# Token rows in token order, gathered by computed slot tokens, in a routed expert layer

### What does this kernel compute?

```python
lg = (t @ w_router_group) + b_router_group            # t: [288, 1024], normalized
grp_1h = one_hot(top_k(lg, 1), N_GROUPS)
le_sel = sum(le * grp_1h[:, :, None], axis=1)         # the chosen group's 4 logits
top_v, top_i = top_k(le_sel, 2)
comb = p_grp * grp_1h * within                        # weight of each token at each expert
for gidx in range(N_GROUPS):
    a = einsum('td,edf->tef', t, w_exp_gate[e0:e1])
    u = einsum('td,edf->tef', t, w_exp_up[e0:e1])
    out = out + einsum('tef,efd->td', silu(a) * u * comb[:, gidx, :, None], w_exp_down[e0:e1])
x = x + out                                           # then a final rmsnorm
```

### Which lines change?

`moe_in` gets 288 rows in token order, one for each token; three plain writes fill it, and neither the zeroing nor the scatter is left. For pairs 1 to 7 the token number in each slot is computed: VectorE builds a one-hot table of a pair (`slot_table`), TensorE multiplies it with a column of token numbers less 4096 (`slot_tokens`, three tiles), VectorE adds 4096 and writes an integer, and GpSimd gathers the pair's 128 rows by these; an empty slot's number is 4096, out of bounds, and its row is not read. Pair 0 of group 0 keeps its one-hot product. In group 0 `turn_slots(1)` moves ahead of the second expert and `turn_slots(0)` of group 1 behind the fourth.

```diff
+    t[:, C_TID:C_TID + 3] = np.arange(128)[:, None] + 128 * np.arange(3) - NONE
...
-    xrows = nc.dram_tensor("moe_in", (E * SLOTS, D), F32, kind="Internal").ap()
+    tok = ctx.enter_context(nc.sbuf_tensor("tok", [128, E // 2], mybir.dt.uint32))
+    xrows = nc.dram_tensor("moe_in", (T, D), F32, kind="Internal").ap()
...
-    FIRST_PAIRS = 2
-    pick = [route[:, 768:768 + 6 * SLOTS].rearrange("p (t n) -> p t n", t=3),
-            place(UNIT + D, 128, 3, 2 * SLOTS)[0]][0:FIRST_PAIRS]
+    TOK_BANK, TOKS = 3, E // 2
+    table = [route[:, 768:768 + 6 * SLOTS].rearrange("p (t n) -> p t n", t=3), place(UNIT + D, 128, 3, 2 * SLOTS)[0]]
+    all_rank, p = place(UNIT + D + 2 * T, 128, 3, E)
...
-        for pr_ in range(2):
-            for hf in range(2):
-                use(("pick", pr_, hf), (6, 7, 3, 4)[2 * pr_ + hf])
+        for hf in range(2):
+            use(("pick", hf), 6 + hf)
+        count[TOK_BANK] += TOKS - 1
         for b in range(8):
             g_base[b] = count[b]
 
-        def pick_rows(pr_):
+        def slot_tokens(q, p):
+
+            pe.wait_ge(sg("table"), TOKS * p + (q + 1))
+            pe.wait_ge(free[TOK_BANK], tok_order(q, p))
+            for t, (t0, n) in enumerate(TILES):
+                ins = pe.matmul(PS[:, TOK_BANK, 0:1], table[q % 2][0:n, t, :], cst[0:n, C_TID + t:C_TID + t + 1],
+                                start=(t == 0), stop=(t == 2))
+            ins.then_inc(full[TOK_BANK], 1)
+
+        def pick_rows():
 
             pe.wait_ge(sg("h2p"), 3)
-            pe.wait_ge(sg("pick"), pr_ + 1)
+            pe.wait_ge(sg("table"), 1)
             for hf in range(2):
                 for t, (t0, n) in enumerate(TILES):
-                    ins = pe.matmul(bank_of(("pick", pr_, hf)), pick[pr_][0:n, t, :],
-                                    h2p[0:n, t, 512 * hf:512 * hf + 512], start=(t == 0), stop=(t == 2))
-                ins.then_inc(full[uses[("pick", pr_, hf)][0]], 1)
+                    ins = pe.matmul(bank_of(("pick", hf)), table[0][0:n, t, :], h2p[0:n, t, 512 * hf:512 * hf + 512],
+                                    start=(t == 0), stop=(t == 2))
+                ins.then_inc(full[6 + hf], 1)
+                if hf == 0:
+                    slot_tokens(1, 0)
...
         def turn_slots(pr_, p, g):
 
-            picked = g == 0 and isinstance(p, int)
-            if not picked:
-                pe.wait_ge(*((sg(f"xg{pr_}"), 16 * (3 * p + g)) if g else (sg(f"xf{pr_}"), 16 * p)))
+            if not picked(pr_, p, g):
+                pe.wait_ge(*rows_landed(pr_, p, g))
             for hf in range(2):
-                if picked:
-                    pe.wait_ge(*taken(("pick", pr_, hf)))
+                if picked(pr_, p, g):
+                    pe.wait_ge(*taken(("pick", hf)))
                 pe.wait_ge(*gtaken("xT", 2 * pr_ + hf, p, g))
                 o = gbank("xT", 2 * pr_ + hf)
...
-            if g == 0 and isinstance(p, int):
-                pick_rows(0)
+            first = g == 0 and isinstance(p, int)
+            if first:
+                pick_rows()
             if g == 0:
                 turn_slots(0, p, 0)
             for e in range(EG):
                 gate_up(e, p, g)
-                if e == 0 and g == 0 and isinstance(p, int):
-                    pick_rows(1)
-                if e == 1 and g == 0:
+                if e == 0 and g == 0:
                     turn_slots(1, p, 0)
-                if e == 1 and g < G - 1:
-                    turn_slots(0, p, g + 1)
+                if e == 1:
+                    if first:
+                        slot_tokens(2, 0)
+                        slot_tokens(3, 0)
+                    else:
+                        turn_slots(0, p, g + 1)
                 if e == 2:
                     turn_act(0, p, g)
                     turn_act(1, p, g)
-                if e == 3 and g < G - 1:
+                    if first:
+                        slot_tokens(4, 0)
+                        slot_tokens(5, 0)
+                if e == 3:
+                    if first:
+                        turn_slots(0, p, g + 1)
+                        slot_tokens(6, 0)
+                        slot_tokens(7, 0)
                     turn_slots(1, p, g + 1)
             turn_act(2, p, g)
...
-            if q == NPAIR - 1:
-                sp.wait_ge(sg("x_out"), 96 * (p + 1))
-                for pr_ in range(FIRST_PAIRS if first else 0, 2):
-                    sp.dma_start(xg[pr_], pair_rows(xrows, pr_, 0)).then_inc(sg(f"xf{pr_}"), 16)
...
-            if unit_no["gout"] <= n < unit_no["gout"] + 2:
-                r = 512 * (n - unit_no["gout"])
-                sp.dma_start(xrows[r:r + 512, :].rearrange("(p c) n -> p c n", p=128), bc(zrow, 128, 4, D)) \
-                    .then_inc(sg("zeroed"), 16)
...
-        def scatter_rows():
-            for t, (t0, n) in enumerate(TILES):
-                for k in range(2):
-                    pool.indirect_dma_start(xrows, bass.IndirectOffsetOnAxis(sid[0:n, 2 * t + k:2 * t + k + 1], 0),
-                                            h2p[0:n, t, :], None, bounds_check=E * SLOTS - 1, oob_is_err=False) \
-                        .then_inc(sg("x_out"), 16)
-
...
         def read_slots(pr_, p, g):
+
+            q = 2 * g + pr_
+            pool.wait_ge(*tok_moved(q, p))
             waited(p)
-            pool.dma_start(xg[pr_], pair_rows(xrows, pr_, g)).then_inc(sg(f"xg{pr_}"), 16)
+            pool.indirect_dma_start(xg[pr_], None, xrows, bass.IndirectOffsetOnAxis(tok[:, q:q + 1], 0),
+                                    bounds_check=T - 1, oob_is_err=False).then_inc(sg(f"xg{pr_}"), 16)
 
         def slots_group(p, g):
             if g == 0:
-                pool.wait_ge(sg("x_out"), 96 * (p + 1))
+                for pr_ in range(2):
+                    if not picked(pr_, p, 0):
+                        read_slots(pr_, p, 0)
                 for pr_ in range(2):
                     pool.wait_ge(*gfilled("xT", 2 * pr_ + 1, p, 0))
                     read_slots(pr_, p, 1)
...
-        pool.wait_ge(sg("zeroed"), 32)
-        pool.wait_ge(sg("h2p"), 3)
-        pool.wait_ge(sg("sid"), 1)
-        scatter_rows()
+        for i, t in enumerate((0, 2, 1)):
+            t0, n = TILES[t]
+            pool.wait_ge(sg("h2p"), i + 1)
+            pool.dma_start(xrows[t0:t0 + n, :], h2p[0:n, t, :]).then_inc(sg("x_out"), 16)
+        pool.wait_ge(sg("x_out"), 48)
...
-        def picked_out(pr_):
-
-            for hf in range(2):
-                copy_out(("pick", pr_, hf), xg[pr_][:, 512 * hf:512 * hf + 512], bank_of(("pick", pr_, hf)))
-
-        picked_out(0)
+        for hf in range(2):
+            copy_out(("pick", hf), xg[0][:, 512 * hf:512 * hf + 512], bank_of(("pick", hf)))
...
+        dstep(ts(all_rank, msk, 0.0, NONE, ALU.is_equal, ALU.mult))
+
+        def slot_table(q, p):
+
+            if q == 2 and isinstance(p, int):
+                dve.wait_ge(*filled(("pick", 1)))
+            elif q >= 2:
+                dve.wait_ge(*tok_filled(q - 2, p))
+            tt(table[q % 2].rearrange("p t (e j) -> p t e j", e=2),
+               bc(cst[:, C_IOTA:C_IOTA + SLOTS].unsqueeze(1).unsqueeze(1), 128, 3, 2, SLOTS),
+               bc(all_rank[:, :, 2 * q:2 * q + 2].unsqueeze(3), 128, 3, 2, SLOTS), ALU.is_equal) \
+                .then_inc(sg("table"), 1)
+
+        def slot_tokens(q, p):
+
+            dve.wait_ge(*tok_filled(q, p))
+            ts(tok[:, q:q + 1], PS[:, TOK_BANK, 0:1], NONE, None, ALU.add).then_inc(free[TOK_BANK], 1)
 
...
         dve.wait_ge(*filled("rank"))
         for t, (t0, n) in enumerate(TILES):
-            ins = tt(first_rank[0:n, t, :], bank_of("rank")[0:n, E * t:E * t + 2 * FIRST_PAIRS], not_in[0:n, t, :], ALU.add)
+            ins = tt(all_rank[0:n, t, :], bank_of("rank")[0:n, E * t:E * t + E], all_rank[0:n, t, :], ALU.add)
         dstep(ins)
-        for pr_ in range(FIRST_PAIRS):
-            tt(pick[pr_].rearrange("p t (e j) -> p t e j", e=2),
-               bc(cst[:, C_IOTA:C_IOTA + SLOTS].unsqueeze(1).unsqueeze(1), 128, 3, 2, SLOTS),
-               bc(first_rank[:, :, 2 * pr_:2 * pr_ + 2].unsqueeze(3), 128, 3, 2, SLOTS), ALU.is_equal) \
-                .then_inc(sg("pick"), 1)
+        slot_table(0, 0)
+        slot_table(1, 0)
...
         pass_weights(dstep)
+        slot_tokens(1, 0)
...
                 for e in range(EG):
                     ins = ts(last_w[t][0:n, SLOTS * e:SLOTS * e + SLOTS], cst[0:n, C_IOTA:C_IOTA + SLOTS],
-                             last_rank[0:n, t, e:e + 1], last_cmb[0:n, t, e:e + 1], ALU.is_equal, ALU.mult)
+                             all_rank[0:n, t, E - EG + e:E - EG + e + 1], last_cmb[0:n, t, e:e + 1], ALU.is_equal, ALU.mult)
...
                 if isinstance(p, int):
                     dve.wait_ge(sg("tail_out"), 32)
                 slots_out(0, p, 0)
+                if isinstance(p, int):
+                    slot_table(2, 0)
+                    slot_table(3, 0)
             if g == 1:
```

(79 more changed lines are left out.)

### What did one profiled run look like?

The page is one execution under the profiler, slowest core; times in us unless marked ns, Lnnn a source line. Parts: engine busy times, 40 slices in busy tenths (PEclk is TensorE's granted clock), DMA queues, the critical chain, the costliest instruction groups (busy, mean ns, idle before and its releaser), DMA issues.

```text
span 761.1 us, 10734 instructions
## 1 busy us (share of the span) xinstructions
PE 707.0 (93%) x4452; PEld 415.6 (55%) x4452; DVE 274.3 (36%) x733; ACT 164.4 (22%) x377; POOL 61.2 (8%) x91
## 2 busy tenths in 40 slices
PE   6999999999999999999999999999998977868984
PEld 3544557777656777777777775543333323323331
DVE  1250122585865651573254352251222101100335
ACT  3221222321455312321222102221101000100014
POOL 3010200010330000000010020030000000000110
PEclk9999999999999999999999999999999989999998
DMA  9983700870598520043144569577999999999981
GB/s 267 348 295 111 222 2 1 295 269 3 162 399 326 167 96 17 1 168 115 51 142 149 201 222 372 219 316 279 428 428 424 420 431 426 421 430 398 428 328 66
DMA packets 44346, 187.27 MB, mean 246 GB/s; under 512 B 5234, under 2 KB 5479, under 8 KB 36100
## 3 DMA queue, kind: packets, MB, share of 16 engines
q1 hardware_dynamic: 34944, 155.52, 52.4%
q0 software_dynamic: 9200, 30.80, 12.2%
q10 hardware_dynamic: 148, 0.20, 0.1%
HBM read 174.43 MB, written 16.83 MB: 251 GB/s over the span
## 4 chain that ended last, share of the span: by engine, by line
PE 77%; DMA 13%; DVE 5%; issue 3%; ACT 1%; POOL 1%; SPq 0%; DVEq 0%; POOLq 0%; ACTq 0%
PE PS L673 13%; PE PS L1021 13%; PE PS L1438 10%; DMA ring<-in_w_exp_down 8%; PE PS L1033 6%; PE PS L768 5%; PE PS L1494 5%; DMA arena<-in_cache_mem_k 2%; PE PS L795 2%; PE PS L684 2%; PE PS L659 2%; PE PS L1320 2%; DMA hT<-moe_out,sid 1%; PE PS L754 1%; PE PS L1470 1%
## 5 line engine op out<-in xcount | busy, mean ns | idle before, releaser
L1438 PE MATMUL PS<-ring,arena 128*64 128x512 f32 x416 | 96.7, 620 | 14.3 <-issue 14.3
L1021 PE MATMUL PS<-hT,ring 128*128 128x288 f32 x384 | 102.1, 414 | 0.0
L1804 ACT ACTIVATE arena<-PS 128x512 f32<-128x512 f32 (+7 forms) x128 | 51.1, 422 | 181.4 <-PE PS L673 50.2
L1021 PEld LDWEIGHTS PS<-hT,ring 128*128 128x128 f32 x384 | 70.1, 190 | 19.6 <-issue 1.5
L1438 PEld LDWEIGHTS PS<-ring,arena 128*64 128x64 f32 x416 | 34.1, 142 | 71.7 <-issue 71.6
L673 PE MATMUL PS<-ring,hT 128*128 128x512 f32 x160 | 70.3, 596 | 0.0
L1804 ACT ACTIVATE brT<-PS 128x256 f32<-128x256 f32 (+4 forms) x37 | 15.7, 424 | 197.0 <-PE PS L1438 150.2
L1033 PE MATMUL PS<-brT,ring 128*128 128x288 f32 x192 | 50.5, 412 | 0.3 <-DVE arena L2604 0.3
L768 PE MATMUL PS<-hT,ring 128*128 128x288 f32 x192 | 49.5, 411 | 1.3 <-DVE small L2370 1.3
L673 PEld LDWEIGHTS PS<-ring,hT 128*128 128x128 f32 x160 | 29.9, 190 | 37.3 <-issue 37.3
L3016 DVE SCALAR_TENSOR_TENSOR brT<-brT,PS 128x256 f32<-128x256 f32 x16 | 6.7, 420 | 107.7 <-ACT brT L1804 107.6
(11 more groups left out here) (396 smaller groups left out, 862.6 us busy)
## 6 DMA issues: line engine op xcount, KB each, us to landing
ring<-in_w_in SPq DMA_DIRECT2D x15, 2048.0 KB, 13.4
ring<-in_w_exp_gate SPq DMA_DIRECT2D x13, 2048.0 KB, 26.6
ring<-in_w_exp_up SPq DMA_DIRECT2D x13, 2048.0 KB, 31.2
ring<-in_w_exp_down SPq DMA_DIRECT2D x8, 2048.0 KB, 26.4
arena<-in_w_exp_down SPq DMA_DIRECT2D x4, 2048.0 KB, 32.0
arena<-in_w_exp_gate SPq DMA_DIRECT2D x3, 2048.0 KB, 17.3
arena<-in_w_exp_up SPq DMA_DIRECT2D x3, 2048.0 KB, 22.2
moe_in<-in_table SPq DMA_DIRECT2D x2, 2048.0 KB, 24.5
```

The costliest lines, as they stand in the source:

```text
L1021: ins = pe.matmul(PS[:, b, 0:T], w[:, 512 * k + 128 * (c % 4):512 * k + 128 * (c % 4) + 128], hT[:, k, :], start=(k == 0), stop=(k == KD - 1))
L1438: ins = pe.matmul(o[64 * hf:64 * hf + 64, :], hg[:, k, 64 * e:64 * e + 64], w[:, :, 512 * k + 256 * hf:512 * k + 256 * hf + 256], start=(k ...
L1804: return act.activation(o, i, f, **kw)
```

### What were the times without the change?

| | |
|---|---|
| median of 3 runs | 766.33 us (763.8 to 766.83) |
| span of the profiled execution | 761.1 us |
| TensorE matmul busy | 707.0 us, 93% |
| VectorE, ScalarE, GpSimd busy | 274.3, 164.4, 61.2 us |
| DMA moved | 187.27 MB, mean 246 GB/s |
| device memory written | 16.83 MB |
| share of the chain that ended last | TensorE 77%, DMA 13%, VectorE 5%, issue 3% |

### What happened to the run time?

Faster: a run takes 0.59% less time than it did.

Twelve runs of each kernel: 760.83 us (756.54 to 764.04) against 766.05 us (761.19 to 767.42), ratio 0.9941, 95% interval 0.9922 to 0.9961. The change makes the kernel about 5 us faster.

A forecast was written before the change was run, and what follows sets the result against it. TensorE's order of work was taken to bound the stage up to 530 us, full DMA from there to 720; 3.7 + 2 + 0.5 = 6.2 us, cut to 5.3 for group 0's later end, gave 761.0 us, range 755.5 to 767.

The forecast's parts named there:

- That the full DMA stretch sets the end: From 530 to 720 us DMA is full (1.01 busy, 421 GB/s); when that starts and what it carries set the end.
- The earlier release: Group 0's second expert releases its weight slot 3.7 us earlier, since pair 1's 6.0 us one-hot product leaves its path.
- Fewer bytes: In the full DMA stretch, gathers of occupied slots move 1.8 instead of 2.6 MB, 2 us less.
- No clearing: Zeroing ran while DMA was full from 200 to 240 us, TensorE idle only 2.8 us there; dropping it gains 0.5 us.
- the strongest rival: Gain is 4 MB less while DMA is full, 200 to 240 us; clearing put back costs 4 to 5 us; no chance given.
- The loss at the end of group 0: Group 0 ends 2 us later on TensorE, losing part of the 6.2 us sum, so 5.3 is taken.
- The way to slower: Small products and moved turns wait, group 0 ends 8 us late, down slots release too late: 771 us; slower 0.12.

### Why was the prediction right?

The forecast was 761.0 us, the measured median is 760.83. (The changed kernel was traced twice, the second time as an unchanged repeat, 760.57 us.) The main cause is that expert 1 of group 0 finishes its gate and up products earlier, because the 6.0 us one-hot product of the second pair no longer stands ahead of it on TensorE: the next weight load goes out 4.0 us sooner by trace, DMA's idle hole there shrinks, and the stretch in which DMA is full starts and ends earlier. With 6 us of matmuls put back at that place and nothing else, the kernel took 767.89 us against 760.57, 7.3 us more and no longer faster than before; with the same matmuls one group later, where DMA is full, it took 761.49. The second cause is 0.8 MB less to move in that full stretch, worth about 1.8 us.

- **That the full DMA stretch sets the end.** The prediction read it from DMA at 1.01 busy for 190 us while TensorE worked 162 us. It held: 6.29 MB of added copies cost 14.1 us, 2.24 us for each MB (known to about a quarter of that). The Trainium skill, DMA: Bandwidth & Descriptors, "Where 436 GB/s comes from", has the fabric's ceiling at 435 GB/s; the stretch ran at 421 to 423 GB/s, which agrees with a full path rather than a slow one.
- **The earlier release: 3.7 us forecast, 4.0 us by trace.** It was the 6.0 us product less a slot-token product (1.2 us forecast, 0.9 measured) and a turn (1.1 us, 1.0 to 1.1 measured). From the head of the stage, the load of the last gate weights, to the release it was 38.15 us before. In the five traces with the gathers and nothing added ahead of the release, whose clock did not drop in that span, it is 34.12 to 34.14 us, 4.0 us less; in the unchanged repeat, with one drop at 501 us, it is 35.47.
- **Fewer bytes: 2 us forecast, 1.8 us by the measured price.** Five reads of 0.52 MB became six gathers of occupied rows. With empty slots read as well, the six moved 1.33 MB more and the last weight loads went out 2.9 us later from a release level to 0.14 us; timed, it was 2.4 us, known to about 2. So a gather moves 0.52 - 0.22 = 0.30 MB (0.29 forecast), and between the release and the last loads GpSimd's DMA queue moved 5.20 MB instead of 6.00.
- **The two apart.** With all rows read the six gathers move 0.52 MB more than the five reads did before, 1.2 us by the price of a MB, and that kernel was still 2.5 us faster than before (0.5 to 3.6 us by its interval). So the earlier release and the missing clearing together are worth about 3.7 us in time, less than the 4.0 us and some tenths that the rows give, but within what the times can tell.
- **No clearing: 0.5 us forecast.** The prediction took both 2 MB writes as running from 200 to 240 us. Only the second was issued there, at 199.91 us; the first went out at 137.85, and from 137 to 180 us TensorE was busy all 43 us with it and without. For the second the forecast went by TensorE's 2.8 us of idle time in those 40 us. Up to the head of the expert stage the repeat is 0.35 us ahead of before. With the two writes put back the kernel took 762.41 us, 0.9960 of before against 0.9941, 1.5 us more, known to about 2, and its trace is 0.8 us behind. So it is small, and the runs do not settle it further. That this is the gain was the strongest rival, with 4 to 5 us to give back; the interval leaves that out.
- **The loss at the end of group 0: 0.9 us taken off, too much by the rows.** Group 0 was to end 2 us later on TensorE. Its last weight slot is released 75.1 us behind the head of the stage in the repeat, which has a clock drop in that span, and 73.8 us in two traces without one (clearing writes put back; all rows read), against 73.1 us before: 0.7 us later without a drop. DMA stayed 0.99 busy from 560 to 565 us in the repeat (392 GB/s, before 427), so it cost a few tenths of a microsecond. In the first trace, where the clock dropped twice in group 0, the same release came 7.4 us later than before, 3.4 us of it brought along, and DMA fell to 0.93 and 0.91 busy for 10 us: the margin is small.
- **The way to slower did not open.** The gather for the second pair was issued at 508.08 us, landed within 3.5 us and was needed at 518.40; no product waited for it. TensorE waited 0.84 us between two slot-token products for VectorE, and 0.34 us at two later places.

That the forecast came within 0.2 us is in part luck. The parts found by row, 4.0, 1.8 and 0.35 us, add up to 6.2 us with nothing lost, and the timed gain is 5.2 us, 3.0 to 6.0 us by its interval; the 0.9 us taken off for group 0 bridges the two, but the rows do not show it as that.

What is not accounted for: from the release to the last loads the repeat is 3.0 us shorter than before, of which the gathers' bytes explain 1.8. DMA ran at 418 GB/s in both, so the rest, 1.2 us, is bytes too: the queue of the weight loads moved 66.15 MB between those two points instead of 66.74, and 66.25 MB with all rows read. Why the last loads go out with less moved was not traced. Clock drops behind the new small products may be a cost that the medians hold and these sums leave out; they are told below.

### What carries over to other kernels?

Where a stage turns from compute order to a full DMA path, as this one does, the end is set by the time of the release that closes the last DMA hole, and by the bytes behind it. Look for the hole in short windows of the DMA share, and count only the work ahead of the release that closes it; the same 6 us of matmuls cost 7.3 us ahead of it and about 1 us behind it. Then take the bytes of the full stretch at their own rate, whatever reads them.

### What did the runs show of the hardware?

A gather whose out-of-bounds rows are skipped saves the bytes of those rows: 128 rows with 0.22 MB of them empty moved 0.30 MB, against 0.52 MB with all read, and it cost GpSimd the same 1.0 us to issue; a plain read took 0.5 us. A skipped row still counts as a packet: from 530 to 730 us GpSimd's queue has 2,112 packets either way, and 341 more of the packets in that window are under 512 bytes where rows are skipped (1,272 against 931). The gather took 3.5 us to land with DMA idle and 8.7 to 11.5 us (medians, first trace and repeat) in the full stretch; with all rows read it was 9.3 to 12.5 us, and the plain reads before took 8.6 to 10.6 us.

TensorE's granted clock drops for some 3 us at a time at places that differ between executions, also where the record shows no idle time ahead of it. Here is the first trace of the changed kernel in 3 us windows (columns as in the windows above):

```profile
485.00:488.00 3.00, 3.00 (x14) 2.01 (x14) 0.00 (x0) 0.00 (x0) 0.00 (x0) 0.81 0.69 287
488.00:491.00 3.00, 3.00 (x5) 1.09 (x5) 0.00 (x0) 0.00 (x0) 0.00 (x0) 0.62 0.02 8
491.00:494.00 3.00, 3.00 (x8) 1.33 (x7) 0.00 (x0) 0.00 (x0) 0.00 (x0) 1.00 0.00 0
```

The kernel before, in the same 16-record product, kept the full clock:

```profile
484.00:491.00 7.00, 7.00 (x20) 3.31 (x20) 0.00 (x0) 0.00 (x0) 0.00 (x0) 1.00 0.01 5
```

The work around the drop in the first trace, and the same product before:

```profile
483.49 0.68 PE L1271 MATMUL PS<-cst,arena 32*128 32x32 f32 x8
484.10 1.96 PE L1281 MATMUL PS<-small,hT 128*128 128x20 f32 x16
485.91 8.81 PE L694 MATMUL PS<-ring,arena 128*128 128x512 f32 x16
```

```profile
484.24 7.11 PE L673 MATMUL PS<-ring,arena 128*128 128x512 f32 x16
```

In 2 us windows the dip reaches 0.50, the lower of the two levels, 1.2 GHz, while TensorE was busy all 12 us from 480 to 492; the product took 8.8 instead of 7.1 us. Ahead of the drop stand 2.4 us of small products, 32 and 20 columns wide, which the kernel before has too. The Trainium skill, TensorE: Matmul & The Clock Gate, "Part 1: The HAM clock gate", puts the low level down to an engine that was idle; the level agrees, but no idle engine stands ahead of this drop. Where TensorE sets the pace such a drop shifts what follows by 1.3 to 1.7 us, so two traces of one kernel (759.1 and 754.9 us here) differ by nearly as much as the change is worth, and rows are to be compared from a common point.

The slot-token products are small too, one column wide. In four of the seven traces of the changed kernel and its variants the clock drops within 1 us after a pair of them or after the turn and the transposes behind such a pair, seven times in all (first trace: at 531 and 555 us), and in the one trace before it does not drop from the head of the stage to 589 us. That the change brings such drops is an inference that no run tested; if it does, it is a cost that the prediction did not count.
